# Mixture-of-experts weight stream: 1 MB half blocks in place of 2 MB blocks

**Profiler page.** How to read it: one execution, slowest core, us unless ns; L and a number is a source line. 1 busy time by engine, 2 the same in 40 slices (tenths; PEclk the granted TensorE clock), 3 DMA queues, 4 the chain that set the end, 5 groups by cost and what they waited for, 6 DMA issues and landing times.

```text
span 1130.9 us, 13055 instructions
## 1 busy us (share of the span) xinstructions
PE 1076.0 (95%) x5173; PEld 477.6 (42%) x5173; DVE 287.7 (25%) x614; ACT 104.2 (9%) x221; POOL 11.1 (1%) x20
## 2 busy tenths in 40 slices
PE   8999999999999999999999999999999999999986
PEld 7888788733333333333333333333333333333322
DVE  4346412322222222222222222222212111122222
ACT  1131430200000000000000000000000000000001
POOL 1100000000000000000000000000000000000000
PEclk9999999999999999999999999999999999999999
DMA  9954258599999999999999999999999999999995
GB/s 360 420 223 143 90 213 367 205 356 422 429 427 429 429 428 429 428 428 429 429 428 428 428 429 428 428 428 429 428 429 428 428 429 429 428 428 428 430 425 212
DMA packets 35493, 436.35 MB, mean 386 GB/s; under 512 B 4400, under 2 KB 4912, under 8 KB 6960
## 3 DMA queue, kind: packets, MB, share of 16 engines
q1 hardware_dynamic: 34464, 435.10, 91.8%
q10 hardware_dynamic: 1008, 0.95, 0.2%
HBM read 434.98 MB, written 1.05 MB: 386 GB/s over the span
## 4 chain that ended last, share of the span: by engine, by line
PE 80%; DMA 13%; SPq 3%; DVE 2%; issue 1%; another core or an unknown queue 1%; ACT 0%; POOL 0%; POOLq 0%; DVEq 0%
PE bank L805 32%; PE bank L842 17%; DMA ring<-in_w 13%; PE bank L527 8%; PE bank L731 5%; PE bank L781 5%; PE bank L737 3%; SPq L352 3%; PE bank L641 2%; PE bank L623 2%; DVE work L1175 2%; PE bank L523 1%; PE bank L709 1%; PE bank L482 1%; PE bank L547 1%; PE bank L576 1%
## 5 line engine op out<-in xcount | busy, mean ns | idle before, releaser
L805 PE MATMUL bank<-ring,work 128*64 128x512 f32 x2048 | 450.9, 593 | 21.9 <-DMA ring<-in_w 21.4
L805 PEld LDWEIGHTS bank<-ring,work 128*64 128x64 f32 x2048 | 147.9, 137 | 304.3 <-issue 274.1
L842 PE MATMUL bank<-ring,work 128*64 128x512 f32 x1024 | 233.6, 598 | 18.1 <-DVE work L1175 18.1
L842 PEld LDWEIGHTS bank<-ring,work 128*64 128x64 f32 x1024 | 67.9, 136 | 141.1 <-issue 115.4
L1165 DVE TENSOR_SCALAR work<-bank 128x512 f32<-128x512 f32 x32 | 22.1, 692 | 388.8 <-PE bank L805 388.8
L527 PE MATMUL bank<-ring 128*128 128x256 f32 x432 | 96.4, 381 | 0.0
L1307 ACT ACTIVATE work<-work 128x512 f32<-128x512 f32 x32 | 20.1, 630 | 727.1 <-DVE work L1165 727.1
L527 PEld LDWEIGHTS bank<-ring 128*128 128x128 f32 x432 | 81.1, 190 | 13.2 <-issue 2.4
L731 PE MATMUL bank<-x2n,work 128*64 128x512 f32 x264 | 63.9, 604 | 0.8 <-DVE work L1090 0.8
L781 PE MATMUL bank<-work 64*128 64x512 f32 x256 | 63.6, 615 | 0.9 <-DVE work L1180 0.9
L1101 DVE TENSOR_TENSOR work<-bank,vec 128x256 f32<-128x256 f32 x64 | 24.2, 419 | 134.5 <-PE bank L737 134.5
(11 more groups left out here) (175 smaller groups left out, 444.9 us busy)
## 6 DMA issues: line engine op xcount, KB each, us to landing
ring<-in_w SPq DMA_DIRECT2D x186, 2048.0 KB, 40.3
ring<-in_w_in SPq DMA_DIRECT2D x16, 1024.0 KB, 24.4
ring<-in_w SPq DMA_DIRECT2D x11, 1024.0 KB, 7.5
ring<-in_w_out SPq DMA_DIRECT2D x4, 1024.0 KB, 4.8
ring<-in_w_up_a SPq DMA_DIRECT2D x2, 1024.0 KB, 10.3
ring<-in_w_up_b SPq DMA_DIRECT2D x2, 1024.0 KB, 7.1
ring<-in_na_rpb SPq DMA_DIRECT2D x1, 1536.0 KB, 19.1
ring<-in_w SPq DMA_DIRECT2D x2, 512.0 KB, 39.0
```

The lines of the kernel that those rows point to most:

```text
L805: last = pe.matmul(bank[CAP * a:CAP * (a + 1), bk, :], kT, pairs[:, pair_of(par, k // 2), at + q * 512:at + (q + 1) * 512], start=False, s ...
L842: last = pe.matmul(bank[CAP * a:CAP * (a + 1), BH, :], fT, pairs[:, pair_of(par, c), at + a * 512:at + (a + 1) * 512], start=f == 0, stop= ...
```

**Timings so far.**

| | us |
|---|---|
| median of three runs | 1133.91 (1132.68 to 1134.43) |
| the profiled execution, its own time | 1132.69 |
| its span in the trace | 1130.9 |
| PE busy | 1076.0 (95% of the span) |
| DVE busy | 287.7 (25%) |
| ACT busy | 104.2 (9%) |
| moved by DMA | 436.35 MB, mean 386 GB/s |

**Reference program.**

```python
xb = x_ext[rows]                              # the tokens routed to this expert
gu = xb @ w1[ex] + b1[ex]                     # w1[ex]: 1024 x 2048, 8 MB
gate = jnp.minimum(gu[:, :D_FF_EXPERT], SWIGLU_LIMIT)
up = jnp.clip(gu[:, D_FF_EXPERT:], -SWIGLU_LIMIT, SWIGLU_LIMIT)
glu = gate * jax.nn.sigmoid(gate * SWIGLU_ALPHA)
yb = ((up + 1.0) * glu) @ w2[ex] + b2[ex]     # w2[ex]: 1024 x 1024, 4 MB
```

**Change tried.** All the experts from 2 to 31 are loaded by `load_halves`: each place is filled by two transfers of 1 MB (128 rows of 8 KB). The first half waits for a release of its own (`half_used`, now counted up after every even k and after f = 1 and f = 5) and signals `first_half`; the second waits for `chunk_used`, as before, and signals `pair_landed`. TensorE waits for the first half before k even (f = 0, 4) and for the second before k odd (f = 2, 6). Places 3 and 5 of the last expert keep their cuts, and experts 0 and 1 are loaded as before.

```diff
-        half_landed = [sem(f"half_landed{n}") for n in range(4)]
+        half_landed = [sem(f"half_landed{n}") for n in range(2)]
+        first_half = [[sem(f"first_half_landed{par}_{c}") for c in range(W1_CH + W2_CH)] for par in range(2)]
...
+            def load_halves(blk, c, par, before):
+
+                sp.wait_ge(half_used, before * BLK + c + 1)
+                load_half(blk, c, par, 0, first_half[par][c])
+                sp.wait_ge(chunk_used, before * BLK + (PRE + c + 1))
+                load_half(blk, c, par, 1, pair_landed[par][c])
...
-            for c in range(BLK):
-                if c not in SPLIT:
-                    load_chunk(2, c, 0, PRE + c + 1)
-                    continue
-                sp.wait_ge(half_used, SPLIT.index(c) + 1)
-                load_half(2, c, 0, 0, half_landed[2 + SPLIT.index(c)])
-                sp.wait_ge(chunk_used, PRE + c + 1)
-                load_half(2, c, 0, 1, pair_landed[0][c])
-            for c in range(BLK):
-                load_chunk(3, c, 1, PRE + BLK + c + 1)
-            with sp.Fori(2, E // 2 - 1) as j:
+            with sp.Fori(1, E // 2 - 1) as j:
                 for par in range(2):
                     for c in range(BLK):
-                        load_chunk(2 * j + par, c, par, (2 * j + par - 2) * BLK + (PRE + c + 1))
+                        load_halves(2 * j + par, c, par, 2 * j + par - 2)
             for c in range(BLK):
-                load_chunk(E - 2, c, 0, (E - 4) * BLK + PRE + c + 1)
+                load_halves(E - 2, c, 0, E - 4)
             for c in range(BLK):
                 if c not in LAST_CUTS:
-                    load_chunk(E - 1, c, 1, (E - 3) * BLK + PRE + c + 1)
+                    load_halves(E - 1, c, 1, E - 3)
                     continue
...
-                    elif k % 2 == 0:
+                    elif halves is None and k % 2 == 0:
+                        pe.wait_ge(pair_landed[par][k // 2], landings)
+                    elif halves is not None and k % 2 == 0:
+                        pe.wait_ge(first_half[par][k // 2], halves)
+                    elif halves is not None:
                         pe.wait_ge(pair_landed[par][k // 2], landings)
...
                     if k % 2:
                         last.then_inc(chunk_used, 1)
-                    if first and k == 0:
+                    else:
                         last.then_inc(half_used, 1)
...
-                    elif f % 4 == 0:
+                    elif f % 4 == 0 and halves is None:
+                        pe.wait_ge(pair_landed[par][c], landings)
+                    elif f % 4 == 0 and not last_one:
+                        pe.wait_ge(first_half[par][c], halves)
+                    elif f == 0:
+                        pe.wait_ge(first_half[par][c], halves)
+                    elif f % 4 == 2 and halves is not None and (f == 2 or not last_one):
                         pe.wait_ge(pair_landed[par][c], landings)
...
-                    if first and f == 1:
+                    if f % 4 == 1:
                         last.then_inc(half_used, 1)
```

More of the change, by code:

```diff
@@ L291, in build_block @@
                      5: [(2, slice(0, 2048)), (3, slice(2048, 3072)), (4, slice(3072, 4096))]}
-        SPLIT = [0, W1_CH]
         def pair_of(par, c):
@@ L790, in _, with expert_block @@
             TURN_F = 4
-            def expert_block(b, par, landings, first=False, last_one=False):
+            def expert_block(b, par, landings, halves=None, first=False, last_one=False):
                 if not first:
@@ L797, in expert_block @@
                         pe.wait_ge(xgT_ready, 2 * b + (k // 4 + 1))
-                    if last_one and k // 2 == 3:
+                    if last_one and k // 2 == W1_CH - 1:
                         pe.wait_ge(piece_landed[k - 6], 16)
-                    elif k % 2 == 0:
+                    elif halves is None and k % 2 == 0:
[3 more added lines that the diff above has]
+                    elif halves is not None:
                         pe.wait_ge(pair_landed[par][k // 2], landings)
@@ L860, in _ @@
             expert_block(1, 1, 16)
-            pe.wait_ge(half_landed[2], 16)
-            pe.wait_ge(half_landed[3], 16)
             with pe.Fori(1, E // 2 - 1) as j:
                 for par in range(2):
-                    expert_block(2 * j + par, par, j * 16 + 16)
-            expert_block(E - 2, 0, E // 2 * 16)
-            expert_block(E - 1, 1, E // 2 * 16, last_one=True)
+                    expert_block(2 * j + par, par, j * 16 + 16, j * 16)
+            expert_block(E - 2, 0, E // 2 * 16, (E // 2 - 1) * 16)
+            expert_block(E - 1, 1, E // 2 * 16, (E // 2 - 1) * 16, last_one=True)
             n_over = pe.value_load(ctrl[0:1, OVER:OVER + 1], min_val=0, max_val=OVER_MAX)
```

**Estimate beforehand.** The prediction took the DMA stream plus a constant tail to bound the kernel: 1133.9 us, plus 8 us for added packets, less 1 us gained at the start, gave 1141 us, between 1132 and 1151 us.

**After the run.** The kernel now needs 1.0% more time.

| | before | after |
|---|---|---|
| median, us | 1134.17 (1132.68 to 1135.0, 4 runs) | 1143.97 (1143.3 to 1145.19, 4 runs) |
| ratio, 95% interval | | 1.0101 [1.0086, 1.0115] |
| profiled span, us | 1130.9 | 1142.0 |
| stream in 600 to 700 us | 429 GB/s | 422 GB/s |

A forecast was written before the change was run, and what follows sets the result against it.

The forecast's parts named there:

- The stream sets the end: Experts 2 to 31: DMA engines never free from about 260 us, so the end is the stream's end plus a constant tail.
- The DMA engines get slower with 8 KB rows: Streaming experts 2 to 31: 424 GB/s instead of 429, 890.3 us instead of 880.0, 10.3 us more, taken as 8 us.
- Rows of 8 KB and twice the landing signals: Packets added to the stream of experts 2 to 31, named together as the cost, taken as 8 us.
- A gain of about 1 us at the start: While expert 0 is consumed, as in 250 to 255 us, half releases close part of DMA's idling: 1 us gained.
- The last gate and up matmuls wait for place 3 of the last expert: At the kernel's end, chunk 3, already loaded in halves, releases these matmuls; the work behind is fixed; no size given.

**Why the prediction was right, and where its sizes were off.**

The forecast was slower, by 7 us; the kernel became slower by 9.8 us in the medians, 1.0% in the ratio. **The main cause is the length of the rows.** Each place of the ring that holds the weights (2 MB) is filled in 256 rows of 8 KB instead of 128 of 16 KB, and each extra row costs a DMA engine 9.5 ns (8 more rows an engine, if they are dealt evenly), so a place takes 4.971 us in place of 4.895 and the stream falls from 429 to 422 GB/s. A kernel that changed only the rows (and their order in HBM), with one transfer and one signal for a place and the waits of before, ran at 422 GB/s and took 1.0126 [1.0109, 1.0143] times as long; one that doubled the transfers and signals but kept rows of 16 KB ran at 429 GB/s and took 1.0014 [1.0003, 1.0024].

- **The stream sets the end: held.** The DMA share was 1.01 through the steady part before and after, and TensorE starved for data late in both. The work behind the last expert's gate and up matmuls began 11.2 us later, and the spans differ by 11.1.
- **The DMA engines get slower with 8 KB rows: held, but rested on a weak row.** The rate of 424 GB/s was taken from five microseconds early in the kernel. The same stretch, with the same code in it, read 418 after the change and between 424 and 429 in the experiments, so it could not tell 424 from 429. What was measured is 422. The forecast worked out 10.3 us from 424, lowered that to 8 us, and came to 7 us with 1 us of gain at the start; 176 places at 76 ns are 13.4 us. That 424 stood so near to 422 was luck, and so, in part, was how near the sum came. A window should be as long as the steady part allows: 760 us of it give the price of a place to about a nanosecond.
- **Rows of 8 KB and twice the landing signals (the packets that report a transfer as landed) were named together as the cost: half wrong.** The signals cost nothing that the rate shows. Twice as many of them moved 325.68 MB in 760 us, against 325.63, and 8 KB rows with the few signals of before moved 320.64 MB, against 320.63 with many.
- **A gain of about 1 us at the start, because a place is released by halves: not shown.** The forecast read 360 GB/s at 250 to 255 us as DMA engines that idle for releases, but their share there was 0.98; they were really free earlier, at 210 to 215 us (share 0.07, 28 GB/s) and 225 to 230 us (0.51). Between 225 and 300 us the kernel after moved data at 394 GB/s, and three kernels with 8 KB rows and the waits and releases of before at 385, 385 and 392: 9 GB/s over 75 us are 1.6 us, but those three differ among themselves by nearly as much. Over the whole kernel the change cost about 2 us less than the price of its rows (11.2 against 13.4), and less than two transfers of 8 KB rows with the waits of before did (1.0101 [1.0086, 1.0115] against 1.0127 [1.0110, 1.0144]). Both point to a gain of that order from working by halves, but the intervals overlap, the two ratios come from different sets of runs, and with the halves contiguous in HBM a kernel with those waits had a span of 1142.1 us against 1142.0 after the change. It stays open.
- **The last gate and up matmuls wait for place 3 of the last expert: misread.** The row in the chain of waits had 32 matmul records, and eight are one step, so it held four steps, places 2 and 3: the wait was for the whole of place 2. It changed nothing in the sum, since half landings there gave only about 0.2 us: place 3's second half landed at 1106.5 before (issued at 1061.4, 45.1 us to landing) and the matmuls ended 2.1 us behind it; after, at 1117.9 and 1.9 us.

The other reading of the page after, that SyncE is the bottleneck because its queue holds 29% of the chain, falls with four kernels. With one transfer a place in 8 KB rows there were half as many to issue, and it was as slow (1145.6 us); with as many transfers in 16 KB rows the queue had 28% and the rate was the full one (1133.03 us). Two kernels with the same transfers in 8 KB rows had 51% and 8% in the chain and took 1145.44 and 1145.77 us, so the share doesn't follow the time at all. Where issues take 4.24 us each instead of 0.33, while the DMA engines' share is 1.01, the DMA engines are the likelier limit.

The Trainium skill, page "DMA: Bandwidth & Descriptors", section "Rules for kernel authors", advises 128 partitions and at least 1 MiB for each DMA. Here the size of the transfer was not what counted: transfers of 1 MB in rows of 16 KB ran at 429 GB/s, those of 2 MB in rows of 8 KB at 422 and in rows of 4 KB at 410.

The same page of the Trainium skill, section "Why small descriptors are slow (HBM only)", gives the DMA a fixed overhead for each packet, works it out for a descriptor of 256 B, and finds joining descriptors worth it only up to that size. The kind of cost, one for each piece, agrees with these runs; the 9.5 ns a row, still 1.6% of the time at 8 KB, are this case's own.

**What to carry to other kernels.**

When a stream keeps the DMA engines full for the whole kernel, finer transfers don't shorten it, and what counts is the number of rows, not of transfers or signals. If a tile must be cut, a cut that leaves the rows whole (here by partitions) cost the stream nothing that the rate shows, while a cut of the rows costs at every row. But such halves are not the halves of this change: each holds every second partition of both contraction steps, TensorE waited for both of them, and no run shows that they can let it start earlier. Otherwise cut only where someone waits. And price such a change by a long stretch of the steady part, in bytes moved at a full DMA share; the share itself read 1.01 with rows of 16 and of 8 KB.

**What the runs showed of the hardware that was not expected.**

- A row costs a DMA engine 9.4 to 9.5 ns on top of its bytes (rows dealt evenly to 16 engines), alike from 16 to 8 KB and from 16 to 4 KB, while a landing signal, a packet of its own, costs none that can be seen: 1 ns or less of 4.9 us.
- Loading every second partition, with a stride in SBUF and in HBM, ran at the full 429 GB/s (325.68 MB in 760 us against 325.63).
- Reading 8 KB out of every 16 KB in HBM was as fast as reading contiguous blocks (320.61 MB against 320.67 in 760 us).
- Shorter rows went with a shorter backlog. From issue to landing a transfer of 2 MB took 40.3 us in the median with 16 KB rows, 32.4 with 8 KB and 23.7 with 4 KB; one of 1 MB took 39.3 us with 16 KB rows and 26.5 with 8 KB. None of these ran the DMA engines dry between 300 and 1060 us (share 1.01, and 1.03 with 4 KB rows).
